# A bidirectional mLSTM and pooling block on eight cores: the last two tiles of the backward pass get their own order, the shift of the head norm moves to GpSimd, and the last output norm is done by halves

## The diff under test

`order()` stops its loop at tile 17 and hands the rest to a new function, `last_tiles()`, which places the steps of the scans of tiles 17 and 16, the head norms of 18, 17 and 16, the output projections of 19 to 16 and the remaining pooling pieces by a hand-made number each. `nm` is gone from VectorE: GpSimd makes the negated mean (before `rs`) and the product with the reciprocal root (behind it), in all 16 tiles. In all tiles `sct` comes ahead of `rs`, and `hn`, `hT` and `ym` come a little later in the list. The last tile's output norm is made of two halves: sum of squares, scaling and store each over 512 columns.

```diff
 def fa_list(T):
-    return [(2.5, [("bn", T)]), (2.0, [("rs", T)]), (0.5, [("nm", T)]), (2.5, [("hn", T)]), (0.5, [("sct", T)]),
-            (1.5, [("hT", T), ("ymt", T)]), (5.0, [("ym", T)])]
+    return [(2.5, [("sct", T), ("bn", T)]), (2.5, [("rs", T)]), (4.2, [("hn", T)]), (1.5, [("hT", T), ("ymt", T)]), (5.0, [("ym", T)])]
+def last_tiles(bulk):
+    pieces = [s for _, e in bulk for s in e]
+    placed = [(0.0, [("ldx", 17), ("ldh", 16)])]
+    for T, at in ((17, (0.1, 1.2, 2.8, 4.6, 5.8, 7.2, 8.4)), (16, (9.2, 10.0, 10.3, 11.8, 12.6, 13.0, 14.0))):
+        placed += [(t, e) for t, (_, e) in zip(at, scan_list(1, T))]
+    for T, at in ((18, (0.0, 2.0, 4.0, 6.3, 11.0)), (17, (9.0, 10.5, 12.5, 15.0, 18.2)), (16, (14.6, 17.0, 19.5, 22.5, 24.0))):
+        placed += [(t, e) for t, (_, e) in zip(at, fa_list(T))]
+    for T, at in ((19, (2.0, 7.0, 10.5, 12.2, 14.0)), (18, (19.5, 23.0, 27.0, 27.2, 29.0)), (17, (26.8, 30.4, 34.2, 34.4, 36.5))):
+        placed += [(t, e) for t, (_, e) in zip(at, fb_list(T))]
+    placed += [(14.1, [("ldx", 16)])]
+    placed += [(t, [("px", 15, i)]) for i, t in enumerate((0.3, 5.0))]
+    placed += [(t, [("pz", 8, j)]) for j, t in enumerate((10.3, 12.0, 14.2, 16.5))]
+    placed += [(t, [("band", 8, j)]) for j, t in enumerate((13.6, 16.0, 18.3, 18.8))]
+    placed += [(34.0, [("wo", 16, 0), ("oo", 16, 0)]), (37.0, [("osqh", 0), ("osh",)]), (37.5, [("wo", 16, 1), ("oo", 16, 1), ("osqh", 1), ("os", 16)])]
+    placed += [(40.0, [("outth", 0), ("outsth", 0), ("outth", 1), ("outsth", 1)])]
+    return [s for _, e in sorted(placed, key=lambda p: p[0]) for s in e]
@@ order()
-        while bulk and (w + bulk[0][0] / 2 <= share * 1.001 or T == 16):
+        while bulk and w + bulk[0][0] / 2 <= share * 1.001:
...
-        steps += merged(scan_list(1, T) + ([(6.0, [])] if T <= 17 else []), fa_list(T + 1) if T < 31 else [], fb_list(T + 2) if 16 < T < 30 else [], part)
-    steps += merged(fa_list(16) + [(3.0, [])], fb_list(18) + fb_list(17)) + [s for _, e in fb_list(16) for s in e]
+        if T == 17:
+            steps += last_tiles(bulk)
+            break
...
+        steps += merged(scan_list(1, T), fa_list(T + 1) if T < 31 else [], fb_list(T + 2) if T < 30 else [], part)
@@ GpSimd, rs
             e.tensor_scalar_add(out=k.RS[:, 0:4], in0=k.MV[:, :, 1], scalar1=EPS).then_inc(s["pool_rs1"], 1)
-            pool.wait_ge("pool_rs1", n + 1)
-            e.tensor_tensor(out=k.RS[:, 4:8], in0=k.RS[:, 0:4], in1=k.MH[:, 0:4], op=ALU.pow).then_inc(s["pool_rs"], 1)
+            e.tensor_tensor(out=k.RS[:, 8:12], in0=k.MV[:, :, 0], in1=k.MH[:, 4:8], op=ALU.mult).then_inc(s["pool_rs1"], 1)
+            pool.wait_ge("pool_rs1", 2 * n + 2)
+            e.tensor_tensor(out=k.RS[:, 4:8], in0=k.RS[:, 0:4], in1=k.MH[:, 0:4], op=ALU.pow).then_inc(s["pool_rs2"], 1)
+            pool.wait_ge("pool_rs2", n + 1)
+            e.tensor_tensor(out=k.RS[:, 8:12], in0=k.RS[:, 8:12], in1=k.RS[:, 4:8], op=ALU.mult).then_inc(s["pool_rs"], 1)
@@ GpSimd, new
+        elif kind == "osh":
+            pool.after("act", "osqh", 0)
+            e.tensor_scalar(out=k.SS[:, 6:7], in0=k.SS[:, 4:5], scalar1=1.0 / D, scalar2=EPS,
+                            op0=ALU.mult, op1=ALU.add).then_inc(s["pool_osh"], 1)
+        elif kind == "os" and a[0] == 16:
+            pool.after("act", "osqh", 1)
...
+            e.tensor_scalar(out=k.SS[:, 7:8], in0=k.SS[:, 5:6], scalar1=1.0 / D, scalar2=None, op0=ALU.mult).then_inc(s["pool_os1"], 1)
...
+            e.tensor_tensor(out=k.SS[:, 1:2], in0=k.SS[:, 6:7], in1=k.SS[:, 7:8], op=ALU.add).then_inc(s["pool_os1"], 1)
+            pool.wait_ge("pool_os1", 17)
+            e.tensor_tensor(out=k.SS[:, 2:3], in0=k.SS[:, 1:2], in1=k.MH[:, 0:1], op=ALU.pow).then_inc(s["pool_os"], 1)
@@ ScalarE
-            act.after("dve", "nm", T)
+            act.after("pool", "rs", T)
...
+        elif kind == "osqh":
...
+            e.activation(out=k.JUNK[:, cols], in_=k.OO[1][:, cols], func=AF.Square, accum_out=k.SS[:, 4 + half:5 + half]).then_inc(s["act_osqh"], 1)
@@ VectorE
-        elif kind == "nm":
-            T = a[0]
-            dve.after("pool", "rs", T)
-            e.scalar_tensor_tensor(out=k.RS[:, 8:12], in0=k.MV[:, :, 0], scalar=-1.0, in1=k.RS[:, 4:8],
-                                   op0=ALU.mult, op1=ALU.mult).then_inc(s["dve_nm"], 1)
...
+        elif kind == "outth":
...
+            e.scalar_tensor_tensor(out=k.OO[1][:, cols], in0=k.OO[1][:, cols], scalar=k.SS[:, 2:3], in1=k.G_OUT[:, cols],
+                                   op0=ALU.mult, op1=ALU.mult).then_inc(s["dve_outth"], 1)
```

More of the change, by code:

```diff
@@ L137, in fb_list @@
             (1.0, [("outt", T), ("outst", T)])]
+def last_tiles(bulk):
+    pieces = [s for _, e in bulk for s in e]
+    assert sorted(pieces) == sorted([("px", 15, i) for i in range(2)] + [(n, 8, j) for n in ("pz", "band") for j in range(4)]), pieces
+    placed = [(0.0, [("ldx", 17), ("ldh", 16)])]
[12 more added lines that the diff above has]
+    return [s for _, e in sorted(placed, key=lambda p: p[0]) for s in e]
 def fold_lists(b):
@@ L172, in order @@
     steps += [("ldx", 30), ("ldx", 29)]
-    for T in range(31, 15, -1):
-        if T >= 17:
-            steps += [("ldc", T - 1), ("ldqv", T - 1)]
+    for T in range(31, 16, -1):
+        steps += [("ldc", T - 1), ("ldqv", T - 1)]
+        if T == 17:
+            steps += last_tiles(bulk)
+            break
         if T == 30:
-            steps += [("ldx", 31)]
-        if 16 <= T <= 28:
+            steps += [("ldx", 31), ("ldh", 29)]
+        if T <= 28:
             steps += [("ldx", T)]
-        if T == 30:
-            steps += [("ldh", 29)]
-        if 17 <= T <= 29:
+        if T <= 29:
             steps += [("ldh", T - 1)]
         part, w = [], 0.0
-        while bulk and (w + bulk[0][0] / 2 <= share * 1.001 or T == 16):
+        while bulk and w + bulk[0][0] / 2 <= share * 1.001:
             part.append(bulk.pop(0))
             w += part[-1][0]
-        steps += merged(scan_list(1, T) + ([(6.0, [])] if T <= 17 else []), fa_list(T + 1) if T < 31 else [], fb_list(T + 2) if 16 < T < 30 else [], part)
-    steps += merged(fa_list(16) + [(3.0, [])], fb_list(18) + fb_list(17)) + [s for _, e in fb_list(16) for s in e]
+        steps += merged(scan_list(1, T), fa_list(T + 1) if T < 31 else [], fb_list(T + 2) if T < 30 else [], part)
     return steps
@@ L348, in build_program @@
     k.ZW = fresh("zw", [128, 4, 8], F32)
-    k.MH = fresh("mh", [128, 4], F32)
+    k.MH = fresh("mh", [128, 8], F32)
     k.SSR = fresh("ssr", [128, 16], F32)
@@ L434, in build_program @@
     for i in range(3):
-        nc.sync.wait_ge(sems[f"outst{i}"], 16 * len([T for T in range(16, 32) if T % 3 == i]))
+        nc.sync.wait_ge(sems[f"outst{i}"], 16 * len([T for T in range(16, 32) if T % 3 == i]) + (16 if i == 1 else 0))
     return nc
@@ L595, in sp_program @@
             e.dma_start(out=k.OO[T % 3][:], in_=k.xl[T * 128:(T + 1) * 128, :]).then_inc(s[f"ldx{T % 3}"], 16)
+        elif kind == "outsth":
+            half = a[0]
+            cols = slice(half * 512, (half + 1) * 512)
+            sp.after("dve", "outth", half)
+            e.dma_start(out=k.out[0:128, cols], in_=k.OO[1][:, cols]).then_inc(s["outst1"], 16)
         elif kind == "outst":
@@ L665, in pool_program @@
     load_w_mx(pool, k, w_in_v, 0)
-    e.memset(k.MH[:], -0.5).then_inc(s["pool_mh"], 1)
+    e.memset(k.MH[:, 0:4], -0.5).then_inc(s["pool_mh"], 1)
+    e.memset(k.MH[:, 4:8], -1.0).then_inc(s["pool_mh"], 1)
     e.memset(k.SUF[:, 3, :], 0.0).then_inc(s["pool_suf3"], 1)
-    pool.wait_ge("pool_mh", 1)
+    pool.wait_ge("pool_mh", 2)
     for kind, *a in pool.plan.steps:
@@ L770, in pool_program @@
                 pool.wait_ge("cst1", 32)
+                pool.wait_ge("ct3", 128)
+                pool.after("pe", "S", 0, 31)
+                pool.after("pe", "gate", 7)
             e.tensor_tensor(out=c[:, :, :], in0=c[:, :, :], in1=k.SKIP.unsqueeze(2).broadcast_to([128, 8, 128]),
@@ L786, in pool_program @@
             e.tensor_tensor(out=k.YM[T % 2][:, :, :], in0=k.TT[:, :, :], in1=k.SMZ[p % 2][:, :, t:t + 128], op=ALU.mult).then_inc(s["pool_ym"], 1)
+        elif kind == "osh":
[4 more added lines that the diff above has]
+            pool.after("act", "osqh", 1)
+            pool.after("dve", "outt", 17)
+            e.tensor_scalar(out=k.SS[:, 7:8], in0=k.SS[:, 5:6], scalar1=1.0 / D, scalar2=None, op0=ALU.mult).then_inc(s["pool_os1"], 1)
+            pool.after("pool", "osh")
+            pool.wait_ge("pool_os1", 16)
+            e.tensor_tensor(out=k.SS[:, 1:2], in0=k.SS[:, 6:7], in1=k.SS[:, 7:8], op=ALU.add).then_inc(s["pool_os1"], 1)
+            pool.wait_ge("pool_os1", 17)
+            e.tensor_tensor(out=k.SS[:, 2:3], in0=k.SS[:, 1:2], in1=k.MH[:, 0:1], op=ALU.pow).then_inc(s["pool_os"], 1)
         elif kind == "os":
@@ L956, in act_program @@
             op.then_inc(s["act_hn"], 1)
+        elif kind == "osqh":
+            half = a[0]
```

(14 more changed lines are left out.)

## What the kernel has to compute

```python
def rms_norm(x, g):
    y = x * lax.rsqrt(jnp.mean(x * x, axis=-1, keepdims=True) + EPS)
    return y * g

# x (4, 4096, 1024) float32, D_MIX = 2048, 4 heads of 256, chunk 128
u = rms_norm(h, norm_in_g)
pool_x, pool_z, m_x, m_z = split(u @ w_in)                 # 4 x 1024 columns
y_pool = pool_mixer(pool_x, pool_w, pool_scale) * silu(pool_z)   # windows 2/4/8/16 minus self, then a 256x256 per group
c = silu(centred_depthwise_conv(m_x, conv_w, conv_b))      # 5 taps
q, k, v = headwise(c, w_q), headwise(c, w_k), headwise(m_x, w_v)
h_fwd = mlstm_chunkwise(q, k, v, gates[0])                 # state C (256 x 256) and n per head, chunk by chunk
h_bwd = flip(mlstm_chunkwise(flip(q), flip(k), flip(v), flip(gates[1])))
hm = h_fwd + h_bwd
hm = (hm - mean(hm)) * lax.rsqrt(var(hm) + EPS)            # per head
y_m = (hm * mh_norm_w + skip_w * c) * silu(m_z)
out = rms_norm(h + concatenate([y_pool, y_m]) @ w_out, norm_out_g)
```

## Where the time went without the edit

| | |
|---|---|
| time of the kernel (median of 3 runs) | 873.73 us (871.65 to 875.47) |
| time of the profiled execution | 878.95 us |
| span of its slowest core (core 4) | 877.9 us (cores: 859.1 to 877.9) |
| granted TensorE clock of that core | 0.929 of full speed |
| busy: PE, DVE, ACT, POOL | 684.5, 425.4, 358.5, 192.2 us |
| PE busy from 600 to 700 us | 94.58 of 100 us |
| PE busy from 820 to 830, 830 to 840, 840 to 850 us | 8.85, 2.00, 8.65 of 10 us |
| PE busy from 850 to 860, 860 to 870, 870 to 878 us | 6.76, 8.43 of 10 us, 0.39 of 8 us |

### Its profile

How to read it: one execution, slowest core, us unless ns; L and a number is a source line. 1 busy time by engine, 2 the same in 40 slices (tenths; PEclk the granted TensorE clock), 3 DMA queues, 4 the chain that set the end, 5 groups by cost and what they waited for, 6 DMA issues and landing times.

```text
span 877.9 us, 15535 instructions; the slowest of 8 cores (859.1 to 877.9 us)
## 1 busy us (share of the span) xinstructions
PE 684.5 (78%) x4928; PEld 413.5 (47%) x4928; DVE 425.4 (48%) x883; ACT 358.5 (41%) x655; POOL 192.2 (22%) x272
## 2 busy tenths in 40 slices
PE   0284896899887778778456679999999999999755
PEld 0133453555444434434223456666666666666532
DVE  1560142424356746656435536555555555555444
ACT  3142333455544554634424444444444444444421
POOL 2430110100201001001000005233333333333343
PEclk9987789899999969999959899999999999999978
DMA  9998669565766583665995348143444343434311
GB/s 203 149 159 112 130 166 206 96 138 134 174 146 164 173 235 104 147 208 130 175 223 161 109 144 199 68 149 129 144 133 147 129 147 129 148 130 133 112 48 72
DMA packets 123647, 127.39 MB, mean 145 GB/s; under 512 B 74304, under 2 KB 92480, under 8 KB 122544
## 3 DMA queue, kind: packets, MB, share of 16 engines
q1 hardware_dynamic: 113776, 113.51, 47.5%
q0 software_dynamic: 9792, 12.89, 10.6%
HBM read 83.18 MB, written 39.08 MB: 139 GB/s over the span
## 4 chain that ended last, share of the span: by engine, by line
PE 55%; DMA 12%; DVE 12%; issue 10%; ACT 5%; POOL 3%; SPq 2%; DVEq 1%; ACTq 0%; POOLq 0%
PE ps_mm L1427 12%; PE ps_mm L1215 9%; PE ps_mm L1384 8%; PE ps_mm L1372 6%; PE ps_mm L1231 5%; DMA sb_ut<-sb_xn 5%; DMA sb_ct<-sb_ctb 4%; DVE sb_cs L1108 3%; DMA sb_xt<-xl 3%; PE ps_pd L1336 3%; PE ps_bb L1323 2%; ACT sb_hn L954 2%; DVE sb_vaf L1051 1%; PE ps_bb L1320 1%; DVE sb_var L1055 1%
## 5 line engine op out<-in xcount | busy, mean ns | idle before, releaser
L1215 PE MATMUL ps_mm<-sb_ut,sb_w_mx 128*128 128x512 bf16 (+1 forms) x512 | 136.5, 419 | 57.6 <-DMA sb_ut<-sb_xn 53.1
L1215 PEld LDWEIGHTS ps_mm<-sb_ut,sb_w_mx 128*128 128x128 bf16 x512 | 52.8, 107 | 122.5 <-issue 79.8
L1108 DVE SCALAR_TENSOR_TENSOR sb_cs<-sb_cs,sb_gd,ps_pd 128x514 f32<-128x514 f32 x112 | 83.9, 749 | 51.5 <-PE ps_pd L1336 46.1
L902 ACT ACTIVATE sb_cb<-sb_cs,sb_gd 128x514 bf16<-128x514 f32 x120 | 85.6, 721 | 11.4 <-DVE sb_cs L1108 11.1
L1231 PE MATMUL ps_mm<-sb_mxt,sb_cd 128*128 128x512 bf16 x320 | 84.3, 396 | 6.3 <-POOL sb_mxt L689 4.2
L847 ACT ACTIVATE sb_mxt<-ps_mm 128x512 bf16<-128x512 f32 (+1 forms) x64 | 37.7, 593 | 117.2 <-PE ps_mm L1215 117.0
L858 ACT ACTIVATE sb_ctb<-ps_mm,sb_sm 128x512 bf16<-128x512 f32 x64 | 43.6, 686 | 66.1 <-PE ps_mm L1231 66.0
L676 POOL TENSOR_SCALAR sb_ssr<-sb_ssr 128x1 f32<-128x1 f32 x32 | 10.0, 313 | 262.9 <-ACT sb_junk L833 262.7
L1336 PE MATMUL ps_pd<-sb_vaf,sb_ct 128*128 128x257 bf16 x120 | 25.4, 297 | 48.6 <-DVE sb_cs L1108 32.1
L778 POOL TENSOR_TENSOR sb_tt<-sb_tt,sb_c 128x1024 f32<-128x1024 f32 x15 | 31.9, 2127 | 138.5 <-DVE sb_tt L1148 138.5
L1427 PE MATMUL ps_mm<-sb_w_out,sb_ypt 128*128 128x512 bf16 x256 | 62.0, 386 | 0.0
(11 more groups left out here) (150 smaller groups left out, 1172.5 us busy)
## 6 DMA issues: line engine op xcount, KB each, us to landing
sb_xt<-xl SPq DMA_DIRECT2D x32, 512.0 KB, 6.0
sb_oo<-xl SPq DMA_DIRECT2D x16, 512.0 KB, 6.7
out<-sb_oo SPq DMA_DIRECT2D x16, 512.0 KB, 2.9
HF_s<-sb_hf SPq DMA_DIRECT2D x14, 512.0 KB, 2.9
sb_hf<-HF_s SPq DMA_DIRECT2D x14, 512.0 KB, 7.7
VAR_s<-sb_var SPq DMA_DIRECT2D x16, 257.0 KB, 3.9
UT_s<-sb_ut SPq DMA_DIRECT2D x8, 512.0 KB, 5.0
C_s<-sb_ctb SPq DMA_DIRECT2D x4, 1024.0 KB, 6.7
```

The costliest lines, as they stand in the source:

```text
L902: e.activation(out=k.CB[T % 2][h][:, :, :], in_=k.CS[h][:, :, :], func=AF.Copy, scale=k.GD[:, T - 16, 4 * d + h:4 * d + h + 1]).then_inc(s ...
L1108: op = e.scalar_tensor_tensor(out=k.CS[h][:, :, :], in0=k.CS[h][:, :, :], scalar=scale, in1=k.PD[:, :, 0:257], op0=ALU.mult, op1=ALU.add)
L1215: op = e.matmul(ps[:, 0:n], lhsT=k.WMX[:, kc, cc * 128:(cc + 1) * 128], rhs=k.UT[b % 2][:, kc, 2:2 + n], start=(kc == 0), stop=(kc == 7))
```

## A guess before measuring

It took TensorE as the limit through most of the backward pass and list order in the last 71 us; 14.5, 2.5 and 1 us, about 18, less 6 to 7 left about 11.5 us, hence 862 us, range 857 to 868.

## Timing with the edit

Run time went up by 0.69%.

The changed kernel takes 879.67 us (median of 6 runs) against 875.65 us for the kernel before (6 runs). The medians differ by 4.0 us; the ratio, 1.0069 with an interval from 1.0038 to 1.0099, says 3.3 to 8.7 us slower, about 6 us in its middle. The prediction was 862 us.

A forecast was written before the change was run, and what follows sets the result against it.

The forecast's parts named there:

- that the change acts only in the last 71 us, because in the tiles ahead TensorE is the limit: Most of the backward pass: TensorE limits, 94.58 us busy of 100; the change acts for good only from tile 17's scan on.
- the removal of the little negated-mean step from VectorE: Through most of the backward pass: taking the small `nm` off VectorE should be worth nearly nothing.
- The rival for the slower side: In each of 16 tiles transposes wait about 1 us; with new tail waits about 880 us; chance of slower 0.04.
- The gain at the end: From the scan of tile 17 on: about 18 us can go, less new waits, leaving about 11.5 us.
- New waits: In the rebuilt end: four places where the new order still makes engines wait, 1.5 to 2 us each, 6 to 7 us.
- The three waits of scan pieces for `ho`: In the end: `oo` of a half tile ahead of `ho` on VectorE; each scan piece may wait for a 3.4 us projection.
- The clock: Behind the end's long wait: eight matmuls go from 3.41 to 1.89 us, about 2.5 us saved with their neighbours.
- The halves of the last output norm: In the 7.4 us tail behind the last matmuls: halving square, scale and store saves an estimated 1 us.
- TensorE's old waits: In the old last 71 us: 8.3 us for `ho`, 4.6 for `hn`, 1.6 for `ym`, 14.5 us together.

## Afterwards

### Why the prediction was wrong

**The main cause.** The change set `sct`, a GpSimd multiplication of 1.90 us, ahead of `rs`, the reciprocal root of the head norm, on GpSimd. There it starts right behind GpSimd's root of the output norm, which also releases VectorE's scaling of an output tile, and the scaling, 1.28 us alone, takes 2.70 us beside it (2.63 in the first tile), in 13 of 15 tiles. TensorE's scan steps wait for VectorE, and the twelve tiles from 29 to 17 take 274.3 us in place of 264.0. With `sct` put back behind `rs` and nothing else undone, the scaling took 1.28 us, the twelve tiles 264.0 us, and the kernel was 0.74% faster than before (interval 0.45 to 1.03%) where the change as made was 0.69% slower. With `sct` left in place but made to wait for the scaling the kernel was 0.97% faster (interval 0.53 to 1.42%). With `sct` moved alone in the old kernel it was 1.72% slower (interval 1.28 to 2.16%). All three say that it is the overlap of these two instructions.

**The step that failed: that the change acts only in the last 71 us, because in the tiles ahead TensorE is the limit.** The diff reorders the list of every tile, and the prediction put that at nearly nothing: it looked at the removal of the little negated-mean step from VectorE and, as a rival, at waits of the transposes, not at what `sct` would run beside. A busy share of 94.58 us in 100 was taken as slack on the other engines. But each tile has points where TensorE waits for VectorE's state update: 10.3 us in all over the stretch before, 15.3 us after. Delaying VectorE by 1.42 us a tile cost 0.86 us a tile, 60% of it. The waits of the trace hold 6.8 us of the 10.3 us that the tiles became longer (5.0 more for the state update, 1.8 for a PSUM tile that the residual addition empties). On two cores whose traces hold all the matmuls (core 7 before, core 4 after), TensorE's idle time grew by 7.7 us (12.9 to 20.6), and the other 2.6 us stand in its busy time (251.0 to 253.6): the same 1,872 matmuls last as long each, but overlap less.

**The collision could have been read beforehand.** The kernel before has it once, near its end, in the timeline (start, duration, engine, line; POOL is GpSimd with `sct`, DVE is VectorE with the scaling):

```profile
856.21 1.89 POOL L771 TENSOR_TENSOR sb_c<-sb_c,sb_sm 128x1024 bf16<-128x1024 bf16 x1
...
856.48 2.70 DVE L1175 SCALAR_TENSOR_TENSOR sb_oo<-sb_oo,sb_ss,sb_g_out 128x1024 f32<-128x1024 f32 x1 [4.61 <-POOL sb_ss L796]
```

One instruction at twice the duration of its fifteen sisters, with `sct` beside it, was the price of the new order, and times thirteen it is not small. The Trainium skill states the rule too, in "SBUF — State Buffer": by its section "Who interferes with whom" a VectorE instruction with two SBUF inputs contends with a GpSimd instruction that reads SBUF, and by its section "🎯 Summary: rules for kernel authors" the second of the two to issue stands until the first is done. The trace agrees: the scaling, both of whose tensor inputs lie in SBUF, ends 1.07 us after `sct` whose 1.90 us do not change, while VectorE's instructions beside `sct` that take one input from PSUM or have only one keep their time (state update 0.75 us, pooling product 0.69 us, head statistics 1.40 us). That a shared way of reading SBUF is the reason was not isolated by a run; that the overlap is, was.

**The rival for the slower side: the longer `rs` and the later `hn` (ScalarE's normalisation of the heads) make the transposes wait, about 1 us in each tile, 880 us.** The 880 us are near the measured 879.67, but by luck, for the cause was another. The transposes' wait for `hn` is 2.6 us in total over the twelve tiles in both kernels, and with only `sct` put back the longer `rs` and later `hn` cost nothing (264.0 us, as before).

**The gain at the end: about 11.5 us of the last 71.** The direction was right; the sum was too big. The end shrank by 4.2 us as made and by 6.4 us (71.2 to 64.8) with `sct` put back. Three terms were mis-sized. New waits were put at 6 to 7 us; with `sct` put back they measure 10.1 us. The three waits of scan pieces for `ho`, VectorE's output of the scan, are as foreseen (4.4 us), but a 4.1 us wait was missed: pooling matmuls wait for a PSUM tile that VectorE's gating product (`ymt`) of tile 17 empties, and that step stands behind a tile's scaling, bound in turn to GpSimd's last gating step (`ym`) of tile 18, and behind the head statistics of 16. The clock, whose gain was put at 2.5 us, falls again behind that wait: granted 0.66 on the mean of 5 us in the changed kernel, between the levels of 1.2 and 2.4 GHz, and with `sct` put back the eight matmuls there take 3.10 us, others 1.89. The halves of the last output norm, put at 1 us, gave 0.55 us from the last residual addition to the end (7.4 to 6.85 us). A fourth was a little too small: TensorE's old waits were 15.7 us and not 14.5, for 1.2 us of waiting for the state update was left out of them. So 15.7 less 10.1, with the 0.55 from the halves, makes about 6.2 of the 6.4 us.

With `sct` put back the kernel took 862.37 us, which is the predicted number, but by luck: the kernel before took 869.63 us beside it, so the gain was 0.74%, about 6.4 us, and not the 11.5 us of the prediction.

### What to carry to other kernels

When a change moves a step of GpSimd in its queue, look at what VectorE runs at that moment, above all an instruction with two tensors from SBUF; here a pair that costs 1.28 and 1.90 us apart cost 1.42 us more together. Search the trace of the kernel before for single instructions with twice the duration of their group (least, median and greatest of a line): each may be a collision that a reordering makes regular. And a reordering inside a list that every tile uses is priced for every tile, not only where the new code stands.

### What the runs showed of the hardware that was not expected

Of the two instructions only the one that started second paid. `sct` took 1.90 us with and without the overlap. The scaling started 0.27 us later and ended at 724.40 us (721.70 + 2.70), 1.07 us after `sct` ended at 723.33 us (721.43 + 1.90): it did nearly all of its 1.28 us of work after that. In the first tile `sct` started 0.34 us ahead, and the scaling, at 2.63 us, again ended 1.08 us after it. This is standing still, not sharing at a lower rate.

The other way round stands in the first pass of the kernel before, with VectorE's normalisation of a tile (two tensors from SBUF) first and a GpSimd step on a single column second:

```profile
328.76 1.28 DVE L989 SCALAR_TENSOR_TENSOR sb_xn<-sb_xt,sb_ssr,sb_g_in 128x1024 bf16<-128x1024 f32 x1
...
328.85 1.24 POOL L676 TENSOR_SCALAR sb_ssr<-sb_ssr 128x1 f32<-128x1 f32 x1 [18.21 <-ACT sb_junk L833]
```

There GpSimd's step took 1.24 us, where its median is 0.19, and VectorE's kept its 1.28. A small step paid the same way: the negated mean on VectorE, 0.15 us as the median, once took 1.31 us in the kernel before, started 0.61 us behind `sct` (837.33 us, 1.90 us long) and ended 0.02 us after it.

```profile
837.94 1.31 DVE L1137 SCALAR_TENSOR_TENSOR sb_rs<-sb_mv,sb_rs 128x4 f32<-128x4 f32 x1
```
